# Sample attention: the K and V pages issued by one queue instead of two

### What does this kernel compute?

```python
def one(args):
    pt, qi, ki, vi = args
    kp = cache_k[pt].reshape(past, N_ATT_HEADS, 2, ATT_HEAD_DIM)
    vp = cache_v[pt].reshape(past, N_ATT_HEADS, ATT_V_DIM)
    kf = jnp.concatenate([kp, ki.astype(kp.dtype)], axis=0)
    vf = jnp.concatenate([vp, vi.astype(vp.dtype)], axis=0)
    return _diff_attention(qi[None], kf[None], vf[None], q_pos, k_pos, rel_bias, lam)[0]
return lax.map(one, (page_table, q, k, v))
```

### What does the change do?

The loop over V's chunks leaves GpSimd, which then has no work in this stage. SyncE issues both, in the order K0, K1, V0, K2, V1, ..., K63, V62, V63. The loads themselves, their slots and their waits stay as they are.

```diff
                 cache_k = A["cache_k"][0].rearrange("g p h m d -> g p (h m d)")
+                cache_v = A["cache_v"][0].rearrange("g p h d -> g p (h d)")
                 for k in range(STEPS):
                     load(sp, cache_k, kp, k_land, k_free, k)
+                    if k >= 1:
+                        load(sp, cache_v, vp, v_land, v_free, k - 1)
                     if k == 0:
                         sp.wait_ge(T["rows_zero"], 1)
                         for h in range(H):
                             sp.dma_start(rows[head(h, M), :], A["const_rows"][h * M:(h + 1) * M, :]).then_inc(T["small"], 16)
-
-            @block.gpsimd
-            def _(pool):
-                pool.wait_ge(T["tab"], 16)
-                cache_v = A["cache_v"][0].rearrange("g p h d -> g p (h d)")
-                for k in range(STEPS):
-                    load(pool, cache_v, vp, v_land, v_free, k)
+                load(sp, cache_v, vp, v_land, v_free, STEPS - 1)
```

### What does the profiler show before the change?

One profiled execution on the slowest core, in us unless ns is written; L12 is line 12 of the kernel. 1 busy time (PEld: TensorE's weight loads), 2 busy tenths in 40 slices (PEclk: granted clock), 3 DMA queues, 4 the chain that ended last, 5 costly groups with the idle time before them and its releaser, 6 DMA issues. The chain is left out here.

```text
span 4085.4 us, 54925 instructions
## 1 busy us (share of the span) xinstructions
PE 2453.5 (60%) x16502; PEld 1093.5 (27%) x16502; DVE 2541.4 (62%) x6416; ACT 1462.2 (36%) x4211; POOL 1280.8 (31%) x1334
## 2 busy tenths in 40 slices
PE   5999756689695456464465455455446446546543
PEld 3445534466442112121121122012112112112110
DVE  1101145466474788677667767767767767866775
ACT  0110033233201456543444444444444344444443
POOL 0000000234200334444344444444434444444442
PEclk8999968899797666576576567557567557657655
DMA  9102130899724789999999999999999999999997
GB/s 352 52 22 60 27 1 1 305 410 413 281 89 162 316 364 419 403 421 420 412 419 421 416 410 417 418 413 417 417 399 421 415 411 417 421 418 415 417 420 328
DMA packets 245930, 1343.86 MB, mean 329 GB/s; under 512 B 47288, under 2 KB 60825, under 8 KB 94084
## 3 DMA queue, kind: packets, MB, share of 16 engines
q0 software_dynamic: 164352, 1174.49, 69.8%
q1 hardware_dynamic: 58704, 134.61, 9.8%
q10 hardware_dynamic: 22580, 31.27, 2.2%
HBM read 1319.30 MB, written 20.97 MB: 328 GB/s over the span
## 5 line engine op out<-in xcount | busy, mean ns | idle before, releaser
L1532 PE MATMUL psum<-sb_ring,sb_fold_weighted 128*32 128x256 f32 x8448 | 1009.6, 572 | 1300.7 <-PEq L62 1224.0
L1730 DVE CUSTOM_DVE_ANT_0 sb_ring<-sb_ring,sb_h_four 128x1024 f32<-128x1024 f32 x1056 | 1265.4, 1224 | 652.4 <-DMA sb_ring<-in_uv,sb_experts 614.5
L1500 POOL DMA_INDIRECT sb_ring<-in_uv,sb_experts x1056 | 1135.5, 1075 | 1682.8 <-POOLq L62 1525.8
L1532 PEld LDWEIGHTS psum<-sb_ring,sb_fold_weighted 128*32 128x32 f32 x8448 | 264.3, 134 | 2016.2 <-issue 2009.0
L1635 ACT ACTIVATE sb_gelu<-sb_dots 128x1 f32<-128x1 f32 x1056 | 210.4, 199 | 995.0 <-ACTq L62 988.9
L793 POOL DMA_DIRECT2D sb_v_pages<-in_cache_v x256 | 134.9, 527 | 938.8 <-issue 753.1
L1640 ACT ACTIVATE sb_fold_weighted<-sb_fold,sb_expert_w 128x32 f32<-128x32 f32 x1056 | 339.3, 321 | 34.4
L1555 PE MATMUL psum<-sb_w_pq,sb_h2T 128*128 128x512 f32 x576 | 337.4, 740 | 10.0 <-PEq L62 7.3
L1637 ACT ACTIVATE sb_expert_w<-sb_gelu,sb_gates 128x1 f32<-128x1 f32 x1056 | 311.2, 295 | 34.6
L377 PE MATMUL psum<-sb_w_qkv,sb_hT_tile 128*128 128x512 f32 (+1 forms) x432 | 189.1, 598 | 0.0
L1614 ACT COPY sb_h_four<-sb_h_tiles 32x1024 f32<-32x1024 f32 x180 | 187.5, 1042 | 4.2
(11 more groups left out here) (218 smaller groups left out, 2671.7 us busy)
## 6 DMA issues: line engine op xcount, KB each, us to landing
sb_k_pages<-in_cache_k SPq DMA_DIRECT2D x256, 256.0 KB, 6.2
sb_v_pages<-in_cache_v POOLq DMA_DIRECT2D x256, 256.0 KB, 6.3
sb_w_ada<-in_w_ada SPq DMA_DIRECT2D x12, 2048.0 KB, 17.4
sb_ring<-in_uv,sb_experts POOLq DMA_INDIRECT x1056, 13.3
sb_w_pq<-in_w_pq ACTq DMA_DIRECT2D x4, 2048.0 KB, 12.8
sb_w_qkv<-in_w_in SPq DMA_DIRECT2D x3, 2048.0 KB, 19.4
sb_w_bcu<-in_w_in SPq DMA_DIRECT2D x12, 512.0 KB, 6.3
sb_h_tiles<-h_scratch SPq DMA_DIRECT2D x9, 512.0 KB, 8.0
```

Of the source, the lines that this page charges most:

```text
L1500: pool.indirect_dma_start(ring[:, slot, :], None, uv, bass.IndirectOffsetOnAxis(ap=experts[:, u, g, n:n + 1], axis=0))\
L1532: ins = nc.tensor.matmul(psum[q * NS:(q + 1) * NS, bank, at:at + QUARTER], fw[:, slot, :], ring[:, slot, D + q * QUARTER:D + (q + 1) * QUA ...
L1730: dot = nc.vector.tensor_tensor_reduce(ring[:, slot, 0:D], ring[:, slot, 0:D], h2x[:, half], 1.0, 0.0, ALU.mult, ALU.add, dots[:, slot:slo ...
```

### How fast was the old version?

| what | value |
|---|---|
| time, median of 3 | 4086.42 us |
| the profiled execution: its time, its span | 4087.26 us, 4085.4 us |
| TensorE busy (matmul), share of the span | 2453.5 us, 60% |
| DMA over the whole span | 1343.86 MB, 329 GB/s |
| pages of K, from issue to landing | 256 of 256.0 KB, median 6.2 us |
| pages of V, from issue to landing | 256 of 256.0 KB, median 6.3 us |
| mean granted TensorE clock | 0.71 |

### Did it help?

The kernel now needs 7.1% more time.

| | before | after |
|---|---|---|
| median | 4086.6 us | 4377.51 us |
| range (4 runs each) | 4084.97 to 4090.69 | 4374.87 to 4378.15 |
| span of the profiled execution | 4085.4 us | 4375.6 us |

The ratio is 1.0709, with a 95% interval of 1.069 to 1.0728: the kernel became 291 us slower.

A forecast was written before the change was run, and what follows sets the result against it. The prediction took SyncE's issuing to bound the stage: 126 loads of 4.87 us put the last V page 272 us later, what follows unchanged, plus possibly some for TensorE's clock. It forecast 4360 us, range 4335 to 4400.

The forecast's parts named there:

- SyncE's own instructions: In the stage after the change: SyncE issues K and V loads one behind the other, 9.74 us for each chunk.
- What held the stage before: Mid-stage before the change: transfers and TensorE hold it nearly evenly, a chunk costing about 5.2 us.
- The sum: Stage end: 126 loads of 4.87 us from 730.31 put the last V page at 1345.9 us, 272 us later.
- The gap between two groups of issues: SyncE between two chunks' pages: 2.4 us with no page issued must be four loads of page numbers into registers.
- this beat: SyncE's K chunks 1 and 2, needing no free slot, begin 4.87 us apart, taken as one load's time.
- room above its sum: Whole kernel: some more time may come from TensorE if its clock falls while it waits; no separate size given.
- one limit: The stage after the change becomes bound by SyncE, at 9.74 us a chunk, more than transfers or TensorE need.

### Why was the prediction right?

**The main cause** is the one that was forecast: SyncE's own instructions. A load of four pages occupies it for about 4.87 us, nearly half of that in reading page numbers from the table, and with V's loads added it needs two of these for every chunk (four pages of K and four of V), 10.0 us where a chunk took 5.2. In the changed kernel SyncE waited only 2.0 us for slots in the whole stage, TensorE stood 224 us before its matmuls on K pages (6.8 us before the change), and the last V page was issued 288 us later; the kernel took 291 us more. Two runs show it apart from the trace. With two queues kept and SyncE only made to read its numbers twice, the kernel took 4215.61 us (one run) instead of 4087.35. With one queue and all number loads, but each V load put behind the K load three chunks on, it took 4375.14 us, no gain.

**What held the stage before.** The prediction said the transfers and TensorE, nearly evenly, since the DMA engines were busy all the time and TensorE 89 of 100 us. With two queues as before and SyncE relieved of its number loads, the kernel took 4081.27 us (ratio 0.9991, 0.998 to 1.0003), and what SyncE saved became waiting for free slots, 158.3 us. So SyncE did not hold the stage, although with a mean of 5.21 us for each K load it had no room: it had waited 7.2 us in all. Of the two that were named, that run's trace points to TensorE: from 755 to 1075 us it waited for no K page and 1.7 us for V pages. The transfers were full, but in time. The sum did not need this step.

**The gap between two groups of issues.** The prediction took 2.4 us without an issue for the loads of four page numbers, from their absence in the timeline. The trace names them: 265 ns for the load, 150 ns for arithmetic and 18 ns for the check, 0.55 us from one number to the next with the pauses, four times; most of the 0.2 us that are left is the address arithmetic ahead of the first issue. The Trainium skill, page "Runtime: NRT & Kernel Launch", section "Instruction fetch mechanics", gives about 200 ns a register for this instruction, in an account of the register loads that the runtime puts in. Here the kernel's own load of a page number from SBUF took 265 ns, and about as much again went by before the next one could begin.

**The size.** The sum had 126 loads of 4.87 us, the distance between the first two loads in the trace that needed no free slot, and gave 272 us; measured were 288 us at the last V page. The mis-sized term is this beat: after the change, from the first page of K chunk 1 (728.25) to that of V chunk 63 (1362.1 less 1.98) a load took (1360.1 - 728.25) / 126 = 5.01 us on average. Two thirds of the loads keep to 4.85 to 4.95 us, but 16 of the 512 issues took longer, up to 1496 ns against a median of 472, 8 us more than the median in all, and 25 pauses between instructions, 10 us in all, make up the rest; the two loads from which the beat was read had none of these. That is 0.14 us a load, 18 us in all, of which 16 show at the last page because the first of these loads began 2 us sooner than before. The prediction left room above its sum for a falling TensorE clock. The clock did fall (1.00 before, 0.81 after in mid-stage, between the levels of 1.2 and 2.4 GHz, with TensorE busy 63 us in 100 instead of 89), but TensorE was waiting for K pages and SyncE waited only 2.0 us for the slots that TensorE's work frees, so by the waits the clock was not on the path. That the room was enough is luck: something else filled it.

**What the prediction did not see.** It named one limit; there are two, and the longer hides the other. Step k of TensorE turns the keys of chunk k+1 and ends with the values of chunk k-2. V of chunk k-1 waits for the slot of chunk k-4, which TensorE frees at the end of its step k-2; K of chunk k+1 stands behind it in the queue, though TensorE wants it at the start of step k. With the page numbers read once, ahead of the loop, the kernel took 4263.78 us, still 176 us more than before, in a pattern of 8.2 us a chunk; with V moved behind the K three chunks on as well, it took 4101.67 us. Of the 291 us the number loads alone give back 114 when they are taken away, the order alone 2 (no more than the scatter), both together 276. The runs with the numbers read once fetch the same eight pages over and over; whether that alone changes a transfer's time was not tested. The hidden limit also lowered the gain where one reading of the numbers served K and V of a chunk: 190 us were expected and 67 came (4310.34 us, one run), since SyncE then waited 88.4 us for V slots, and issues without address arithmetic kept nearly the same beat.

**The single queue is not the cause.** With the numbers read once and the better order one queue moved 392 GB/s in mid-stage against 408 with two. The Trainium skill, page "DMA: Bandwidth & Descriptors", section "Issuing engines are not separate DMA queues", says that issuing from several engines saves only the time that the sequencer takes to initiate a transfer, "which is usually small relative to the DMA itself". The first half agrees with these runs, apart from the order: one queue also makes a transfer wait for the slot of the one ahead of it. The second half does not hold here: eight pages took 10.0 us to issue with the reading of their numbers, 5.2 us without it, and about 5 us to move. What remains, 14 us of 4087, no run takes apart. The trace with 392 GB/s points to SyncE again: it waited for a slot only once, 9.4 us, its loads began 2.79 us apart on average, so 5.6 us for a chunk, and TensorE waited 28.9 us for K pages from 755 to 1075 us.

### What carries over to other kernels?

Before two streams of loads are put on one queue, add up what the issuing engine spends on each load, register loads and address arithmetic included, and set that against the time of a step; an engine that shows no busy time may have no room at all. If the queue then holds several streams with slots, issue them in the order in which the slots come free, or the wait of one stream delays another. And when a removed limit gives back less than it should, look for the engine's new wait: here, with the page numbers read once, 187 us for a slot, where there had been 2.

### What did the runs show of the hardware?

- Reading one page number from SBUF into a register cost SyncE 0.55 us with its arithmetic and check, nearly as much as issuing a page of 256 KB, which comes every 0.65 us.
- Leaving out the address arithmetic before an issue hardly quickened the issues: they came 0.64 us apart instead of 0.65 (medians), as the issue itself then took 543 ns instead of 472.
- A single queue kept the 16 DMA engines busy all the time (share 1.00), at 392 GB/s in pages of 256 KB.
- DMA engines that are busy all the time need not hold a stage: before the change, with SyncE relieved, they moved 407 GB/s (share 1.01), and TensorE waited 1.7 us for pages in 320 us.
